# Attention: query tiles of every eighth query, and the row of maxima written by one DMA

### Which function is being tuned?

```python
def one_block(qblk):
    s = jnp.einsum('bqgrd,bkgd->bgrqk', qblk, k).astype(jnp.float32) * scale
    p = jax.nn.softmax(s, axis=-1).astype(v.dtype)
    return jnp.einsum('bgrqk,bkgd->bqgrd', p, v)
```

### Which lines change?

Query tile t of a first pass now holds the queries t, t+8, t+16, ... of the block in place of 128 neighbouring ones, and the negated maxima go from the 128 x 8 tile to the row by one DMA, issued by ScalarE's queue. The transposes and the copy are gone. The fills run one unit further ahead: fill 0 of block B+2 stands in the last pair of block B.

```diff
+        def tile_queries(rows, b, t):
+            return rows[:, b * QB + t:(b + 1) * QB:NT_Q]
...
-                            qt, kt = Q1[par][0:QK, q0:q0 + P], K1[par][0:QK, k0:k0 + 512]
+                            qt, kt = tile_queries(Q1[par][0:QK, :], b, t), K1[par][0:QK, k0:k0 + 512]
...
-            def max_row(B):
-                mt, rows = (mtm, QK + 1) if is_mla(B // PER) else (mtg, 1)
-                pe.wait_ge(q["negm_ready"], B + 1 + START)
-                for t in range(NT_Q):
-                    mm = pe.transpose(p1[0:rows, t * P:(t + 1) * P], mt[:, t, :], K.ident[:, :])
-                mm.then_inc(q["mrow_done"], 1)
...
             for r in range(NKT):
                 fill(0, r)
-            max_row(0)
+            fill(1, 0)
...
-                pe.wait_ge(q["mrow_ready"], B + 1 + START)
+                pe.wait_ge(q[f"mrow_ready{B % 2}"], 16 * (B // 2 + 1) + START)
...
                 for u in range(0, NKT, 2):
-                    if not last:
-                        fill(B + 1, u)
+                    if u < NKT - 1 and not last:
+                        fill(B + 1, u + 1)
+                    elif u == NKT - 1 and B + 2 < NSB:
+                        ...
+                        fill(B + 2, 0)
...
                     if u < NKT - 1 and not last:
-                        fill(B + 1, u + 1)
+                        fill(B + 1, u + 2)
...
                 pv(B, NKT - 3)
-                if not last:
-                    max_row(B + 1)
                 pv(B, NKT - 2)
...
             def row(B):
-                act.wait_ge(q["mrow_done"], B + 1 + START)
+                act.wait_ge(q["negm_ready"], B + 1 + START)
                 at, to = (QK, Q1) if is_mla(h) else (0, Q2)
-                act.activation(to[h % 2][at:at + 1, b * QB:(b + 1) * QB], p1[at:at + 1, :], ACT.Copy).then_inc(q["mrow_ready"], 1)
+                act.dma_start(to[h % 2][at:at + 1, b * QB:(b + 1) * QB].rearrange("r (p t) -> r p t", t=NT_Q).bitcast(F32),
+                              mneg[:, :].bitcast(F32)).then_inc(q[f"mrow_ready{B % 2}"], 16)
...
                     unit = B * NKT + u
+                    if u == NKT - 1 and B < NSB - 1:
+                        row(B + 1)
...
                 for u in range(NKT):
-                    if B < NSB - 1:
-                        reduce(B + 1, u)
-                        if u == NKT - 1:
+                    if u < NKT - 1 and B < NSB - 1:
+                        reduce(B + 1, u + 1)
+                        if u == NKT - 2:
                             maxima(B + 1)
+                    elif u == NKT - 1 and B + 2 < NSB:
+                        reduce(B + 2, 0)
```

More of the change, by code:

```diff
@@ L1947, in attention_phase @@
         dsum, rden = (s.sb(n, [P, NT_Q]) for n in ("dsum", "rden"))
-        mx = s.sb("mx", [P, NT_Q, WIDE + 1])
-        mtm = s.sb("mtm", [P, NT_Q, QK + 1])
-        mtg = s.sb("mtg", [P, NT_Q, 1])
+        mx = [s.sb(f"mx{i}", [P, NT_Q, WIDE + 1]) for i in range(2)]
+        mneg = s.sb("mneg", [P, NT_Q], F32R)
         Ost = [s.sb(f"Ost{i}", [P, 4, 2 * HD]) for i in range(2)]
@@ L1962, in attention_phase @@
         names = ("v_loaded0 v_loaded1 zeroed ones ones_set st_done exp_done pv_done acc_done "
-                 "p1_done red_done negm_ready mrow_done mrow_ready ot_copied den_turned den_summed rden_ready turned o_ready "
+                 "p1_done red_done negm_ready mrow_ready0 mrow_ready1 ot_copied den_turned den_summed rden_ready turned o_ready "
                  "stored0 stored1 c_loaded c_v_loaded c_summed c_s_done c_mx_ready c_e_ready c_t_done c_t_ready c_pv_done c_r_ready c_o_ready c_stored w_loaded0 w_loaded1 w_high w_low gains halved ahead_loaded").split()
@@ L2103, in _ @@
             load(0)
-            zero(pool.memset(mtm[:, :, :], 0.0))
             for i in range(2):
@@ L2114, in _ @@
                 pool.wait_ge(q["st_done"], (h - 1) * PER * NKT + START)
+                pool.wait_ge(q["mrow_ready0"], 16 * h + START)
                 if h in (NMLA, NMLA + 1):
@@ L2136, in fill @@
                         t = i // 2 + i % 2 * (NT_Q // 2)
-                        q0 = b * QB + t * P
                         if is_mla(h):
-                            qt, kt = Q1[par][0:QK, q0:q0 + P], K1[par][0:QK, LAT:KEYS]
+                            qt, kt = tile_queries(Q1[par][0:QK, :], b, t), K1[par][0:QK, LAT:KEYS]
                         elif t < NT_Q // 2:
-                            qt, kt = Q1[par][0:HD, q0:q0 + P], K1[par][0:HD, LAT:KEYS]
+                            qt, kt = tile_queries(Q1[par][0:HD, :], b, t), K1[par][0:HD, LAT:KEYS]
                         else:
-                            qt, kt = Q2[par][HD:P, q0:q0 + P], K1[par][HD:P, LAT:KEYS]
+                            qt, kt = tile_queries(Q2[par][HD:P, :], b, t), K1[par][HD:P, LAT:KEYS]
                         mm = pe.matmul(out[:, t * P:(t + 1) * P], qt, kt, start=True, stop=True)
@@ L2150, in fill @@
                         if is_mla(h):
-                            qt, kt = Q1[par][0:QK, q0:q0 + P], K1[par][0:QK, k0:k0 + 512]
+                            qt, kt = tile_queries(Q1[par][0:QK, :], b, t), K1[par][0:QK, k0:k0 + 512]
                         elif c == 0:
-                            qt, kt = Q1[par][0:HD, q0:q0 + P], K1[par][0:HD, k0:k0 + 512]
+                            qt, kt = tile_queries(Q1[par][0:HD, :], b, t), K1[par][0:HD, k0:k0 + 512]
                         else:
-                            qt, kt = Q2[par][HD:P, q0:q0 + P], K1[par][HD:P, k0:k0 + 512]
+                            qt, kt = tile_queries(Q2[par][HD:P, :], b, t), K1[par][HD:P, k0:k0 + 512]
                         mm = pe.matmul(out[:, c * 512:(c + 1) * 512], qt, kt, start=True, stop=True)
@@ L2262, in _ @@
                 last = B == NSB - 1
-                pe.wait_ge(q["mrow_ready"], B + 1 + START)
+                pe.wait_ge(q[f"mrow_ready{B % 2}"], 16 * (B // 2 + 1) + START)
                 if b == 0:
                     pe.wait_ge(q[f"v_loaded{h % 2}"], 16 * (h // 2 + 1) + START)
[L2266 to L2270, removed]
-                for u in range(0, NKT, 2):
-                    if not last:
-                        fill(B + 1, u)
+                for u in range(0, NKT, 2):
+                    if u < NKT - 1 and not last:
+                        fill(B + 1, u + 1)
+                    elif u == NKT - 1 and B + 2 < NSB:
+                        if b == 0:
+                            for part in range(2):
+                                pe.wait_ge(K.qk_loaded[(h + 1) % 2][part], loads(h + 1, part))
+                            if h + 1 in (NMLA, NMLA + 1):
+                                pe.wait_ge(q["ones_set"], h + 2 - NMLA + START)
+                        fill(B + 2, 0)
                     for v in range(u, min(u + 2, NKT)):
@@ L2383, in _ @@
                         context_copy()
-                    if u == NKT - 1 and B < NSB - 1:
-                        row(B + 1)
             copy_ot(NSB - 1)
@@ L2395, in reduce @@
                 if r == 0:
-                    ins = dve.tensor_reduce(mx[:, :, WIDE], made[:, :].rearrange("p (t k) -> p t k", t=NT_Q), AX.X, ALU.max)
+                    ins = dve.tensor_reduce(mx[B % 2][:, :, WIDE], made[:, :].rearrange("p (t k) -> p t k", t=NT_Q), AX.X, ALU.max)
                 else:
                     t, w = divmod(r - 1, WIDE)
-                    ins = dve.tensor_reduce(mx[:, t, w:w + 1], made[:, :], AX.X, ALU.max)
+                    ins = dve.tensor_reduce(mx[B % 2][:, t, w:w + 1], made[:, :], AX.X, ALU.max)
                 ins.then_inc(q["red_done"], 1)
@@ L2403, in maxima @@
                 dve.wait_ge(q["red_done"], (B + 1) * NKT + START)
[L2404 to L2407, removed]
+                if B:
+                    dve.wait_ge(q[f"mrow_ready{(B - 1) % 2}"], 16 * ((B - 1) // 2 + 1) + START)
+                dve.tensor_reduce(mneg[:, :], mx[B % 2][:, :, :], AX.X, ALU.max, negate=True).then_inc(q["negm_ready"], 1)
             def sum_keys(B, half):
@@ L2476, in _ @@
             maxima(0)
+            reduce(1, 0)
             for B in range(NSB):
```

### Where does the old version spend its time?

One profiled execution on the slowest core, in us unless ns is written; L12 is line 12 of the kernel. 1 busy time (PEld: TensorE's weight loads), 2 busy tenths in 40 slices (PEclk: granted clock), 3 DMA queues, 4 the chain that ended last, 5 costly groups with the idle time before them and its releaser, 6 DMA issues. The chain is left out here.

```text
span 3814.3 us, 49890 instructions
## 1 busy us (share of the span) xinstructions
PE 3554.9 (93%) x17665; PEld 2513.4 (66%) x17665; DVE 2912.8 (76%) x5064; ACT 1500.2 (39%) x3094; POOL 175.0 (5%) x263
## 2 busy tenths in 40 slices
PE   6999999698999999989969999996989999999899
PEld 5988788465555545448869887884656555544587
DVE  4549978786778798967745498897877777999676
ACT  4631134491344344441156311344924434444311
POOL 0000000001000000001000000000010000000010
PEclk8999999797999999999989999997979999999899
DMA  7535468517320223124555454685142221220243
GB/s 245 195 140 177 163 187 218 131 36 215 99 67 24 46 50 64 25 78 155 171 153 194 141 179 163 190 216 126 36 88 50 67 57 32 60 46 13 89 170 136
DMA packets 335489, 447.37 MB, mean 117 GB/s; under 512 B 127200, under 2 KB 265856, under 8 KB 318624
## 3 DMA queue, kind: packets, MB, share of 16 engines
q1 hardware_dynamic: 318048, 322.28, 27.8%
q0 software_dynamic: 17216, 122.17, 12.1%
HBM read 290.46 MB, written 153.90 MB: 117 GB/s over the span
## 5 line engine op out<-in xcount | busy, mean ns | idle before, releaser
L2373 ACT ACTIVATE attn_Pb<-attn_ST 128x1024 f32<-128x1024 f32 x544 | 547.6, 1027 | 849.3 <-PE attn_ST L2228 501.7
L2399 DVE TENSOR_REDUCE attn_mx<-attn_p 128x1 f32<-128x1024 f32 x496 | 605.5, 1221 | 214.0 <-PE attn_p L2156 207.8
L2455 DVE TENSOR_TENSOR attn_acc<-attn_acc,attn_Pb 128x1024 f32<-128x1024 f32 x480 | 583.9, 1216 | 24.0 <-ACT attn_Pb L2373 23.0
L2242 PE MATMUL attn_OT<-attn_Pb,attn_V 128*64 128x512 f32 x2176 | 536.6, 607 | 0.0
L1080 DVE SCALAR_TENSOR_TENSOR gate_GY<-gate_win,w_in_fw,gate_GY 128x1096 f32<-128x1096 f32 x240 | 310.8, 1352 | 0.4
L2242 PEld LDWEIGHTS attn_OT<-attn_Pb,attn_V 128*64 128x64 f32 x2176 | 127.9, 136 | 223.6 <-issue 179.2
L619 PE MATMUL chan_b<-w_in_turned,w_in_hi 128*128 128x256 f32 x896 | 257.2, 287 | 17.6 <-DVE chan_hl L835 12.8
L620 PE MATMUL chan_b<-w_in_turned,w_in_lo 128*128 128x256 f32 x896 | 254.3, 284 | 0.0
L621 PE MATMUL chan_b<-chan_hl,w_in_hi 128*128 128x256 f32 x896 | 253.1, 283 | 0.0
L1044 PE MATMUL gate_b<-w_in_hi,w_in_turned 128*128 128x512 f32 x544 | 217.2, 399 | 17.9 <-PEq L378 17.9
L2639 PE MATMUL out_pY<-ahead_hi,out_oTh 128*128 128x512 f32 x544 | 221.0, 406 | 0.0
(11 more groups left out here) (398 smaller groups left out, 7182.4 us busy)
## 6 DMA issues: line engine op xcount, KB each, us to landing
w_in_turned<-scratch_HT POOLq DMA_DIRECT2D x66, 1024.0 KB, 5.4
scratch_HT<-w_in_turned SPq DMA_DIRECT2D x34, 512.0 KB, 3.3
scratch_HT<-chan_hl SPq DMA_DIRECT2D x34, 512.0 KB, 4.8
scratch_G<-gate_GT SPq DMA_DIRECT2D x34, 512.0 KB, 3.1
out_G<-scratch_G SPq DMA_DIRECT2D x30, 512.0 KB, 4.9
scratch_QM<-head_QST SPq DMA_DIRECT2D x34, 384.0 KB, 3.7
scratch_KM<-head_KST SPq DMA_DIRECT2D x34, 384.0 KB, 4.7
w_in_raw<-in_w_in SPq DMA_DIRECT2D x96, 128.0 KB, 3.2
```

The lines of the kernel that those rows point to most:

```text
L2242: mm = pe.matmul(OT[o * HD:(o + 1) * HD, :], V[par][:, kt, :], Pb[unit % NPB][:, o * 512:(o + 1) * 512], start=(kt == 0), stop=(kt == NKT ...
L2373: act.activation(Pb[unit % NPB][:, :], ST[unit % 2][:, :], ACT.Exp).then_inc(q["exp_done"], 1)
L2399: ins = dve.tensor_reduce(mx[:, t, w:w + 1], made[:, :], AX.X, ALU.max)
L2455: ins = dve.tensor_tensor(sums[:, :], sums[:, :], prob[:, :], ALU.add)
```

### What were the times without the change?

| what | value |
|---|---|
| time, median of 3 | 3809.81 us (3808.9 to 3810.7) |
| profiled execution: its own time | 3816.07 us |
| profiled execution: span | 3814.3 us |
| TensorE (PE) busy in the span | 3554.9 us (93%) |
| VectorE (DVE) busy | 2912.8 us (76%) |
| ScalarE (ACT) busy | 1500.2 us (39%) |
| attention of the first layer, 873 to 1660 us: PE, DVE, ACT busy | 774.54, 639.50, 315.01 us of 787 |
| attention of the second layer, 2776 to 3562 us: PE, DVE, ACT busy | 772.27, 642.26, 321.52 us of 786 |

### What did the forecast say?

The prediction took TensorE, by its own queue, to bound the attention. Transposes of 1.04 us and a wait of 0.10 us saved at 30 boundaries gave 34 us, with the DMA hidden and the stride free: 3776 us, between 3758 and 3840.

### Did it help?

The kernel now needs 1.2% more time.

The changed kernel takes 3853.92 us (3852.19 to 3857.5), the one before 3809.88 us (with one run more than in the table above): a ratio of 1.0116, 95% interval 1.0103 to 1.0128, so 44 us slower. Its profiled execution has a span of 3852.5 us, and TensorE is as busy as before, 93% of a longer span.

The account below looks back on a forecast made before the run.

Parts of the forecast that it names:

- What bounds: Attention: TensorE is busy for 775 of 787 us, and at a block's boundary its own queue sets the order.
- What the boundary gives back: Block boundaries: eight transposes (1.04 us) and the fill's wait for ScalarE's copy (0.10 us) go; 30 x 1.14 = 34 us.
- The DMA is hidden: Block boundary: the row's DMA lands in 2.0 us or a microsecond more, within some 4.8 us of room.
- The stride costs nothing: Weight loads of fills: reading every eighth float costs nothing, thought more likely, as a load asks less of memory than matmuls.
- the strongest way to slower: Weight loads of fills: strided loads take twice as long, time about 3865 us; chance of slower 0.25.
- The price of that way: Doubled loads, 0.18 us in the open 17 times a block and fill 0's 0.97 us: some 3 us a block.
- The chances: Whole kernel: 0.67 faster, 0.08 the same, 0.25 slower.

### Why was the prediction wrong?

The main cause of the 44 us: a query tile of every eighth query makes every weight load of the first pass read one float from every 32 bytes, and such a load takes 312 ns where neighbouring floats take 184. With neighbouring queries put back, and the row, its DMA and the order of the fills as changed (the maxima then belong to other queries), the kernel took 3779.3 us: the stride costs 74.6 us, the rest of the change wins 31.7 against a kernel before of 3810.99. (In the attention alone, as traced, it is 81.1 and 38.4 us.)

- **What bounds.** The prediction said that TensorE's own queue bounds the attention. Right: each fill is 0.12 us longer in a GQA block (0.55 against 0.43 us from its start to the values behind it), 16 such fills are 1.9 us of the 2.5 that a GQA block grew, and fill 0, whose eight loads stand in a row, has the rest. In GQA, where VectorE is nearly as busy (276 of 304 us against TensorE's 301 before), nothing was hidden either: with the stride in the GQA heads alone the kernel lost 38.2 us, in the MLA heads alone 35.7.
- **What the boundary gives back.** It counted transposes of 1.04 us and a wait of 0.10 us at 30 boundaries, 34 us. Right in size: 31.7 us measured; in the traces a block became 1.4 us shorter in MLA and 1.3 in GQA.
- **The DMA is hidden.** It took a landing of 2.0 to 3 us against some 4.8 us of room. Right: it landed after 1.9 us, and the next block's first fill started 5.7 us after the issue, 4.6 with neighbouring queries.
- **The stride costs nothing: the step that failed.** The prediction had strided loads as the strongest way to slower, at 3865 us, but thought a free stride likelier, because eight loads of 128 columns in 0.97 us read about 1.06 columns a nanosecond and a matmul's moving columns more than 1.5, so that a load asks less of the memory. That compares two readers of neighbouring floats, and says nothing of one that takes a single float from every 32 bytes. Runs with tiles of neighbouring, every second, every fourth and every eighth query show what decides: a load took 184, 192, 307 and 312 ns at distances of 4, 8, 16 and 32 bytes, and the kernel 3779.3, 3783.66, 3847.4 and 3853.92 us. The eight loads of fill 0 went from 0.97 to 1.99 us, or about 0.53 columns a nanosecond. By the Trainium skill, Advanced Engine Details and Errata, section SBUF Cachelines, a line has 16 bytes and wants at least two hits; the step between 8 and 16 bytes agrees with it.
- **The price of that way.** It was put at some 3 us a block, though its own terms, 16 loads of 0.18 us and a fill 0 longer by 0.97, add up to 3.9. In the traces a GQA block grew by 2.5 us (42.7 to 45.3) and an MLA block by 2.8 (51.4 to 54.2). The terms were too high because a load grew by 128 ns, not by the whole 184; because in MLA a fill that follows scores has its first load ready ahead (0.58 us to the next values in place of 0.55); and because in GQA fill 0's loads run two side by side, so that it grew by 0.5 us (43.2 against 42.7 a block with the stride in fill 0 alone) and only in MLA by 1.0. So the time given for this way, 3865 us, was 11 us above the measured one: the way was described, and held for the less likely one.
- **The chances.** No row of before showed a strided load, and the two outcomes lay some 90 us apart. A range from 3758 to 3840 us covered one of them and missed the other.

What a change of this kind can win was shown too: with query tiles of neighbouring queries and eight DMAs of 4-byte pieces, six of them issued ahead of the boundary, the kernel took 3780.73 us, and with every second query and three of four DMAs ahead 3781.01 us, 0.8% below before. Left open are 11 us: the stride put into the kernel before cost 85.6 us, not 74.6. Within the attention the traces have the same price for both, 81.9 and 81.1 us; time lost to TensorE's lower clock level, by an estimate from the runs' mean clocks 11 us more there and 2 less here, can account for the difference, but no run tested it.

### What carries over to other kernels?

Before an operand of TensorE's weights is given a stride, ask how many of its values share 16 bytes: in these runs a distance of 8 bytes cost 8 ns a load and one of 16 bytes 123. A load that stands in the open, or eight in a row, showed its whole growth here, so count the loads by whether they are hidden. And where a row can be sent in parts, send all but the last part early: in these runs it was the issue, 0.5 to 0.6 us of the issuing engine's queue, that made many small DMAs dear, not their bytes.

### What did the runs show of the hardware that was not expected?

- The cost of a strided load is a step and not a slope: 192 ns at 8 bytes, 307 at 16, 312 at 32.
- A DMA from SBUF to SBUF in 128 pieces lands after 1.9 to 2.1 us in the median whether the pieces have 32, 16, 8 or 4 bytes (1.9, 2.0, 2.0 and 2.1 us), but each issue holds ScalarE's queue for 0.48 us, and for 0.62 us when it follows another.
- In the kernel with neighbouring queries and eight DMAs at the boundary, a wait of 1.79 us of TensorE cost more than itself: the granted clock fell from 1.00 to 0.77 and 0.61 in the 5.3 us behind it, and after another such wait four pairs of matmuls took 0.82 to 0.86 us each in place of 0.46, some 1.5 us more.
- The clock also fell with hardly a wait: with the stride put into the kernel before, TensorE was busy for 6.90 of 7.00 us, through eight transposes and the eight strided loads of fill 0, and behind that the granted clock was 0.55 over 3.6 us.
